# Loading the down phase's ring of combined tiles from ScalarE's queue instead of SyncE's

**Profiler page.** The page is one execution under the profiler, slowest core; times in us unless marked ns, Lnnn a source line. Parts: engine busy times, 40 slices in busy tenths (PEclk is TensorE's granted clock), DMA queues, the critical chain, the costliest instruction groups (busy, mean ns, idle before and its releaser), DMA issues.

```text
span 2699.0 us, 33089 instructions
## 1 busy us (share of the span) xinstructions
PE 2605.0 (97%) x11580; PEld 2115.0 (78%) x11580; DVE 1876.8 (70%) x2527; ACT 824.5 (31%) x1465; POOL 1728.4 (64%) x2092
## 2 busy tenths in 40 slices
PE   9999999999999999998999989999999999989999
PEld 7888888778877887777777867788777878877787
DVE  8975789577956796788778634458876676534476
ACT  2542452345233533433332310013332333200022
POOL 6677333322333232688888856678988888757686
PEclk9999999999999999999999989999999999999999
DMA  7878887878787888455557588747455565697645
GB/s 286 296 261 313 316 301 260 292 273 313 259 288 282 298 287 296 162 179 195 196 191 262 194 334 316 251 147 255 162 188 192 182 203 172 241 344 248 229 138 172
DMA packets 322596, 659.34 MB, mean 244 GB/s; under 512 B 25472, under 2 KB 148608, under 8 KB 313088
## 3 DMA queue, kind: packets, MB, share of 16 engines
q1 hardware_dynamic: 284272, 548.17, 58.7%
q10 hardware_dynamic: 38160, 109.07, 11.1%
HBM read 468.39 MB, written 188.74 MB: 243 GB/s over the span
## 4 chain that ended last, share of the span: by engine, by line
PE 48%; DMA 20%; DVE 12%; POOL 11%; issue 3%; ACT 2%; SPq 2%; ACTq 0%; DVEq 0%
DMA up_quad<-in_quads 13%; PE ps L1553 6%; PE ps L1559 6%; PE ps L1555 6%; PE ps L1336 6%; PE ps L1332 4%; PE ps L1333 4%; DMA w_stage<-in_down_raw 4%; PE ps L1671 3%; PE ps L1665 3%; PE ps L1667 3%; POOL w_lo L785 2%; POOL up_quad L801 2%; DVE item_parts L2188 2%; POOL up_quad L799 2%
## 5 line engine op out<-in xcount | busy, mean ns | idle before, releaser
L785 POOL TENSOR_TENSOR w_lo<-w_stage,w_hi 128x256 fp32r<-128x256 f32 x1280 | 1093.7, 884 | 26.3
L781 POOL CAST w_hi<-w_stage 128x1024 fp32r<-128x1024 f32 (+1 forms) x328 | 381.5, 1163 | 370.2 <-DMA w_stage<-in_weights 146.6
L1553 PE MATMUL ps<-comb_hi,w_hi 128*128 128x512 f32 x1232 | 484.0, 393 | 29.0 <-ACT first_b L1017 17.9
L1555 PE MATMUL ps<-comb_lo,w_hi 128*128 128x512 f32 x1232 | 480.3, 390 | 0.0
L795 POOL TENSOR_TENSOR up_quad<-up_quad 128x128 f32<-128x128 f32 x120 | 65.2, 543 | 532.7 <-DMA up_quad<-in_quads 532.7
L1559 PE MATMUL ps<-comb_hi,w_lo 128*128 128x512 f32 x1232 | 330.2, 390 | 2.5 <-POOL w_lo L785 2.5
L1553 PEld LDWEIGHTS ps<-comb_hi,w_hi 128*128 128x128 f32 x1232 | 231.2, 188 | 90.6 <-ACT first_b L1017 27.1
L1923 DVE SCALAR_TENSOR_TENSOR ps<-conv_in,col,ps 128x512 f32<-128x512 f32 x436 | 294.1, 747 | 0.8
L1559 PEld LDWEIGHTS ps<-comb_hi,w_lo 128*128 128x128 f32 x1232 | 230.9, 188 | 52.5 <-POOL w_lo L785 4.4
L1555 PEld LDWEIGHTS ps<-comb_lo,w_hi 128*128 128x128 f32 x1232 | 231.5, 188 | 47.0
L1322 PE MATMUL ps<-u_hi,w_hi 128*128 128x512 f32 x528 | 207.8, 394 | 0.0
(11 more groups left out here) (270 smaller groups left out, 5265.0 us busy)
## 6 DMA issues: line engine op xcount, KB each, us to landing
w_hi<-split_weights SPq DMA_DIRECT2D x138, 512.0 KB, 4.2
w_lo<-split_weights SPq DMA_DIRECT2D x138, 512.0 KB, 5.3
f_kept<-item_parts ACTq DMA_DIRECT2D x136, 512.0 KB, 4.2
ring<-f_kept SPq DMA_DIRECT2D x68, 1024.0 KB, 9.7
w_stage<-sums_kept SPq DMA_DIRECT2D x240, 256.0 KB, 3.6
w_stage<-in_weights SPq DMA_DIRECT2D x86, 512.0 KB, 4.9
w_stage<-in_up_raw SPq DMA_DIRECT2D x132, 256.0 KB, 3.1
up_quad<-in_quads SPq DMA_DIRECT2D x120, 256.0 KB, 3.0
```

Source lines behind the costliest of these rows:

```text
L781: nc.gpsimd.tensor_copy(w_hi[:, slot, 0:many], w_stage[:, slot, 0:many]).then_inc(w_hi_ready, 1)
L785: last = nc.gpsimd.tensor_tensor(w_lo[:, slot, k:end], w_stage[:, slot, k:end], w_hi[:, slot, k:end].bitcast(F32), ALU.subtract)
L1553: nc.tensor.matmul(ps[:, bank], w_hi[:, slot, first + k], comb_hi[i][:, k], start=start and k == 0, stop=False, skip_group_check=True)
L1555: nc.tensor.matmul(ps[:, bank], w_hi[:, slot, first + k], comb_lo[i][:, k], start=False, stop=False, skip_group_check=True)
```

**Starting point.**

| what | value |
|---|---|
| time, median of 3 (lowest, highest) | 2707.65 us (2706.91, 2712.89) |
| profiled execution: its time; its span | 2700.87 us; 2699.0 us |
| granted TensorE clock over the span | 0.994 |
| busy share: TensorE, its weight loads, VectorE, ScalarE, GpSimd | 97%, 78%, 70%, 31%, 64% |
| SyncE's DMA queue: MB, share of the 16 engines' span | 548.17, 58.7% |
| ScalarE's DMA queue: MB, share | 109.07, 11.1% |
| ring loads: number, KB each, median us from issue to landing | 68, 1024.0, 9.7 |
| down phase matmuls: L1665, L1667, L1671 | 448 each; the lines' idle time before 13.2, 0.0 and 15.4 us |

**Computes.**

```python
    h = h + rms_norm(y @ w_out[i], g_post_mix[i])          # after convolution and attention branches

    u = rms_norm(h, g_pre_ffn[i])
    gate, val = jnp.split(u @ w_up[i], 2, axis=-1)         # 1024 -> 2 x 2816
    gate = causal_depthwise_conv(gate, ffn_dw_w[i], ffn_dw_b[i])
    f = (jax.nn.gelu(gate, approximate=True) * val) @ w_down[i]     # 2816 -> 1024: the down phase
    h = h + rms_norm(f, g_post_ffn[i])

    h = h + (p[i] @ w_ple[i]) * jax.nn.sigmoid(h @ w_ple_gate[i])
```

**Change tried.** SyncE keeps ring tiles 0 to 3, loaded beside the projection's weight blocks, two after the first block and one after each of the next two. Tiles 4, 5 and 6 are loaded by ScalarE once its projection stores are issued. Tiles 7 to 11 are loaded by ScalarE when down blocks 1 to 5 are done, and each tile from 12 on when the block that last reads its slot is done, which is also the point at which SyncE issued it before (behind the weights of the block three further on). `done(a, B_DN + d)` waits on ScalarE for the end of down block d. Nothing is changed in what TensorE, VectorE and GpSimd do.

```diff
-        RING_AT = {}
+        RING_AFTER = {1: [7], 2: [8], 3: [9], 4: [10], 5: [11]}
         for held in range(RING, RINGED):
             group, i = divmod(held - RING, PRODUCTS)
-            RING_AT.setdefault((PRODUCTS * (2 * group + 1) + i) // 2 + 3, []).append(held)
-        for held, at in zip(range(6, RING), (0, 0, 3, 4, 4, 5)):
-            RING_AT.setdefault(at, []).append(held)
+            RING_AFTER.setdefault((PRODUCTS * (2 * group + 1) + i) // 2, []).append(held)
...
+        def load_items(engine, a, x):
+
+            if x < FOURS * PRODUCTS:
+                items_stored(engine, a, items_through(x // PRODUCTS * 4 + 3))
+            else:
+                items_stored(engine, a, items_through(PAIRED + x - FOURS * PRODUCTS))
+            if 8 <= x < RING:
+                engine.wait_ge(ple_stored, 16 * sum(len(projected(i)) for i in range(0, a + 2, 2)))
+            engine.dma_start(ring[x % RING].bitcast(F32).rearrange("p k s t -> p (k s t)"),
+                             f_kept[x].rearrange("p k s -> p (k s)")).then_inc(ring_loaded[x % RING], 16)
...
                 at = n - PLACE[a, B_WP]
-                if 0 <= at < 3:
-                    load_items(a, 2 * at)
-                    load_items(a, 2 * at + 1)
+                for x in ((0, 1), (2,), (3,))[at] if 0 <= at < 3 else ():
+                    load_items(sp, a, x)
                 if b >= B_DN:
                     at = b - B_DN
-                    for x in RING_AT.get(at, ()):
-                        load_items(a, x)
...
+            def down_phase(a):
+
+                for x in (4, 5, 6):
+                    load_items(act, a, x)
+                for d in range(DNS):
+                    done(a, B_DN + d)
+                    for x in RING_AFTER.get(d, ()):
+                        load_items(act, a, x)
...
                 up_phase(a)
                 projection(a)
+                down_phase(a)
                 gate_phase(a)
```

More of the change, by code:

```diff
@@ L619, in load_diff @@
                              diff_kept[ds(2 * k, 2), :, ds(i * T, T)].rearrange("k p t -> p k t")).then_inc(there, 16)
[L621 to L630, removed]
             def load_h_mix(c, k):
```

**After the run.** New time over old: 1.010, so slower.

The changed kernel takes 2730.47 us (median of 5, 2726.30 to 2740.29), the kernel before 2707.0 us in the runs beside it (median of 5, 2697.49 to 2712.89). The ratio is 1.010, 95% interval 1.0077 to 1.0123: about 27 us slower (the medians alone differ by 23.5 us), where 15 us faster was forecast. The profiled execution has a span of 2738.5 us at a granted clock of 0.986, against 2699.0 and 0.994.

The account below looks back on a forecast made before the run. TensorE was taken to bound the kernel (97% busy). Terms of 8 + 5 + 3 - 1 = 15 us off 2707.65 gave a forecast of 2693 us, range 2683 to 2705.

Parts of the forecast that it names:

- The entry: Start of both down phases: weights no longer wait behind eight ring loads; 8 and 5 us of idle, 3 of clock.
- 13 us of idle time: Start of the down phases: 8 us of the first entry's idle 9.81 us, 5 us of the second's 6.47 us.
- 3 us of clock: Through and after both down-phase entries: clock stays up instead of 0.88 and 0.94, 3 us in all.
- should be in time: Ring tiles 4 to 6, issued by ScalarE near 1582, first read in the third down block some 11 us later.
- The later blocks: Later in the down phases: weights share the engines with ring loads; -1 us, uncertain by 6 either way.
- are issued at the same block ends as before: Later in the down phase: the ring loads' issue points stay unchanged; part of the -1 us term.
- The prediction's own rival: Down blocks: weight pieces alternate with large ring pieces, 1.5 us lost on 28 blocks per phase, about 2725 us; chance 0.10.

**Why the prediction was wrong.**

**The main cause.** The ring loads, moved to a second queue, slow the weights that they used to follow. In one queue, a block's weights were issued first and the ring tiles of the same block end stood behind them. In two queues both run at once, and the ring, with pieces of 8 KB per partition against 512 B to 2 KB of the weights, takes most of the bytes: between 1635 and 1655 us of the changed kernel 6.99 MB against 1.05 MB. A quarter megabyte of weights then takes up to 22 us to land. With the ring tiles at their old times and tiles 8 to 33 moved to ScalarE's queue the kernel took 2737 us against 2702 before (ratio 1.012), and with the changed times and tiles 7 to 33 back in SyncE's queue it took 2699 us. So the queue costs about 30 us, more than the 27 us that the change lost. By the stages of the profiled executions it costs 19 us in the two down phases in the first comparison and 35 us in the second. With the ring loads left in ScalarE's queue but held back until the weights had landed, the kernel took 2704.0 us: it is running beside the weights that costs the time, not ScalarE's queue as such.

**That the size of a piece matters is likely, and not shown alone.** With the changed queues and the ring loads cut into four loads with pieces of 2 KB, the kernel took 2700.5 us instead of 2730.5. But this also made the loads four times as many and spread their issue: ScalarE issued six ring tiles in 17.5 us, where it had issued eight in 12.3 us, in bursts of up to three. The Trainium skill (DMA: Bandwidth & Descriptors, "Queues, rings and completion order") says that each DMA engine serves the queues that have work in turn, a whole packet at a time. The trace agrees in kind: both queues progress together, and with the smaller ring pieces the weights' queue had 2.83 of 10.46 MB in 32 us instead of 2.45 of 11.65. The ratio is not one to one in the profile's packets (1737 of the weights to 965 of the ring between 1635 and 1655 us of the changed kernel), which need not be the page's packets; how a turn is counted stays open. The attempt at a control, equally small loads with 8 KB pieces to 32 partitions at a time, took 2872.6 us at about 230 GB/s; it settles nothing about pieces.

**The entry: right in size.** The prediction put 13 us of idle time and 3 us of clock on the start of the two down phases, where a weight load stood behind eight ring loads. With tiles 4 to 6 alone on ScalarE and tiles 7 to 11 no closer together than before, the kernel took 2687.4 us, ratio 0.9957, some 12 us faster; by stage the two phases are 11.0 and 6.8 us shorter. In the 48 us from 2 us before the start of each projection TensorE runs 176 and 193 matmuls there, where the kernel before ran 134 and 164. At the 90 matmuls per 20 us of a stretch without idle time that is an estimated 16 us, the forecast. The changed kernel ran 166 and 198, an estimated 15 us. One premise did not hold: tiles 4 to 6 "should be in time", but in the kernel of 2687.4 us the first of them took 12.94 us to land and TensorE waited for it for 5.13 us.

**The later blocks: the step that failed.** The prediction said that the ring loads "are issued at the same block ends as before" and that weights which "no longer queue behind them but share the engines with them" would cost 1 us, and 7 at most. That term measured about 38 us: 30 us by the queue, and 8 us by a second effect. The sharing showed as weight loads of 21.7 and 22.3 us and as 178 matmuls in 60 us where there had been 240 and 238. The second effect is that the issue times were not all the same. The old schedule spread tiles 8 to 11 over the first blocks; the change delays them until they meet tiles 12 to 18, up to three tiles at one block end. That costs 5.40 us of idle time and a clock of 0.91 in 20 us of the first down phase; with tiles 7 to 11 earlier and tiles 7 to 33 in SyncE's queue in both, the ratio of 0.9987 (0.9969 to 1.0005) became 0.9957 (0.9943 to 0.9971), so the 8 us are uncertain by some 6. By stage the two phases became 1.2 and 7.5 us shorter; in the first the wait of 5.13 us for the ring tile at the entry had taken the place of the later stall. The three parts, 12 us gained, 8 and 30 lost, are steps between the same four ratios and must add up to the measured 27 us but for rounding; that they do confirms nothing. The independent check of the largest is the kernel with the old times and tiles 8 to 33 on ScalarE, 32 us slower.

**Why it was misjudged.** Sharing was weighed as if a queue that is ahead protected nothing. In the one queue the weights kept ahead of the ring loads issued after them, and this order was worth about 30 us. The prediction's own rival named the right mechanism, weights landing late because the second queue's ring pieces run between theirs, and slower by over 0.2% got a chance of 0.10. Its figure of 2725 us lies near the measured 2730 by luck: 1.5 us on 28 blocks of each of two phases is 84 us, which less the entry's 16 gives about 2776 us and not 2725. Measured were 38 us on 56 blocks, 0.7 us each, and not evenly but in a few long stalls. The trace of before had a hint of it: in 1545 to 1760 us ScalarE's stores of 256 KB took a median of 10.2 us to land beside SyncE's full queue, while the weights of the same size, inside that queue, took 4.9 and 5.6 (over all of the phase, with its emptier parts).

**Rivals that fell.** Late ring tiles are not the cause: with every group of ScalarE's held back in its queue until the weights had landed, the kernel took 2704.0 us. The lower clock follows the stalls: in 20 us of the first down phase it was 0.91 with 5.40 us of idle time, and 1.00 in the same place once the closer issue times, and with them the idle time, were gone.

**What to carry to other kernels.**

Before moving bulk loads out of the queue that carries urgent small ones, ask what that queue's order protects: here 1 MB loads that were issued behind 256 KB of weights ran beside them afterwards, and 27 us were lost. Two remedies gave most of it back here: to hold the bulk back until the urgent load had landed (2704.0 us), and to split the bulk into smaller loads with smaller pieces (2700.5 us). Best was to move only loads that stood ahead of the urgent one, and to bring none of the others closer together (2687.4 us). A change that moves loads to another queue also moves their times: check each one's block before and after.

**What the runs showed of the hardware that was not expected.**

- A 1 MB load as one DMA with 8 KB pieces gave 2730.5 us, as four DMAs with 2 KB pieces 2700.5 us, in the same queue with the same bytes. The longest weight loads became shorter (13.4 us instead of 21.7), the median one did not (6.8 us and 6.1).
- With the ring loads going to 32 partitions at a time, 8 KB each, the full DMA engines moved 224 GB/s (busy share 1.03, 1640 to 1690 us); with loads to 128 partitions they moved 392 (1.04, at the entry of the changed kernel). That made the kernel 6.4% slower.
- The profiles of kernels that differ only from the first projection's ring loads on reach that projection up to 10.8 us apart (1563.3 to 1574.1), and 25 executions of the kernel before took 2694.5 to 2714.8 us. So effects of 10 us have to be read by stage or from several runs.
